# Input-projection matmuls moved into the block-attention loop, and memory attention moved behind it

## The chip, the cores and the metric

The kernel runs on all 8 cores of one Trainium2 chip, one batch row per core, with no exchange between cores. The metric is the device time of the slowest core in microseconds (us). Engines: PE is TensorE (matmuls, result in PSUM banks ps0 to ps7), ACT is ScalarE, DVE is VectorE, POOL is GpSimd, SP is SyncE. Each engine works through its own instructions in the order in which they were recorded.

## The reference, cut to what matters

```
proj = x @ w_in                       # 1024 -> 5120 columns
x_m, z_m, q_a, k_a, v_a, z_a, q_c, z_c = split(proj)
out_m = mLSTM(x_m)                * silu(z_m)   # 1024 wide
out_a = moba_attention(q_a,k_a,v_a) * silu(z_a) # 512 wide, 4 heads
out_c = softmax(q_c k_mem^T) v_mem  * silu(z_c) # 512 wide, 4 heads, 256 memory tokens
y = layer_norm(alpha * x + concat(out_m, out_a, out_c) @ w_out)
```

Per core x is 2048 tokens by 1024. MoBA (block attention) gives each query its own causal block of 256 keys and the three best past blocks.

## The kernel before

Everything is held feature-major in one SBUF arena: the transposed input `xT`, and `cat`, 16 chunks of 128 features by 2048 tokens that collect the gated group outputs. The program is a row of stages with a barrier (every engine waits for every other) between them:

1. **Constants and tables.** POOL builds masks and then issues the DMAs of positions, weights and `xT`; SP issues six small parameter loads (`normg` and `skip` among them).
2. **Memory attention.** Projections `qc` and the gate of `cat` 12 to 15 (256 matmuls of 128x512), keys and values of the memory, then 16 rounds of scores, Exp, weighted sum, Ln and Exp for the reciprocal of the denominator.
3. **MoBA projection.** Four weight blocks are loaded after the barrier; 64 tiles (q, v, k, gate) of 8 matmuls each. Then block means, top-3 selection and transposes.
4. **MoBA loop** (L477 to L551): 144 items, 36 per head; 20 of them per head carry a selection mask matmul (`esel`, 8 rows), and every 3rd, 7th, 11th or 15th closes a group of 512 queries. For item idx the recording order is: scores of item idx+3, one dummy matmul `warm` into ps5 (`ND_MOBA = 1`), Exp of item idx on ACT, the weighted sum (`va` x Exp, into ps6) on PE, the sum of Exp on DVE. A closing item adds an f32 matmul with ones (ps7), Ln, a copy of ps6 and an Exp on ACT, and two multiplies on DVE. The scores use ps0 to ps4 in turn (`NB = 5`).
5. **mLSTM projection.** After the barrier, `xm` (two weight blocks), then the gates of `cat` 0 to 3 and 4 to 7 by `ev_silu` (128 matmuls each).
6. Convolution, mLSTM, output projection, LayerNorm.

A helper `S.add` records each operation with what it reads and writes; it turns them into semaphore waits that stand ahead of the operation on its engine, and never reorders. L232 (`mm`), L235 (`act`), L238 (`dma`), L294 and L296 (`copy_evac`, ACT and DVE in turn) are helpers, so most instructions carry their lines.

Of the kernel before, what the change touches and what calls it, by code (L numbers as in the profile page):

```python
# [13 lines left out]
P = 128  # L14
# [123 lines left out]
def build_nc(debug=False):  # L138
# [37 lines left out]
    with ExitStack() as es:  # L176
# [28 lines left out]
        def sb(name, shape, dt):  # L205
            return es.enter_context(nc.sbuf_tensor(name, shape, dt))
# [30 lines left out]
        def dma(q, out, in_, reads, writes):  # L237
            S.add(q, lambda e: e.dma_start(out=out, in_=in_), reads, writes, dma=True)  # L238
# [90 lines left out]
        assert o <= ARENA_BYTES

        dma('pool', wA[:], w_in_v[:, :, 4096:4608], [], ['wA'])
        for j in range(1, 4):
            dma('pool', xT[:, :, j * 512:(j + 1) * 512], xT_v[:, :, j * 512:(j + 1) * 512], [], [('xT', j)])
        dma('pool', wB[:], w_in_v[:, :, 4608:5120], [], ['wB'])
        dma('pool', wC[:], w_kv_v[:, :, 0:512], [], ['wC'])
        dma('pool', memT[:], memT_v, [], ['memT'])
        dma('pool', wD[:], w_kv_v[:, :, 512:1024], [], ['wD'])

        def ev_qc(c, j, pst, pkey):
            copy_evac(qc[:, c, j * 512:(j + 1) * 512], pst[:], [pkey], [('qc', c, j)])  # L340
# [9 lines left out]
        for h in range(4):  # L350
            b = next_bank(0, 4)
            for kc in range(8):
                mm(ps[b][:, 0:256], wC[:, kc, h * P:(h + 1) * P], memT[:, kc, :], kc == 0, kc == 7, ['wC', 'memT'], [('ps', b)])
            copy_evac(kmT[:, h, :], ps[b][:, 0:256], [('ps', b)], ['kmT'])
        for mc in range(2):
            b = next_bank(0, 4)
            for kc in range(8):
                mm(ps[b][:], memT[:, kc, mc * P:(mc + 1) * P], wD[:, kc, :], kc == 0, kc == 7, ['wD', 'memT'], [('ps', b)])
            copy_evac(vm[:, mc, :], ps[b][:], [('ps', b)], ['vm'])


        it = 0
        for h in range(4):
            for j in range(4):
                buf = it % 2
                bS = 0 + 2 * (it % 2)
                bo = 4 + (it % 2)
                bd = 6 + (it % 2)
                it += 1
                for mc in range(2):  # L370
                    mm(ps[bS + mc][:], kmT[:, h, mc * P:(mc + 1) * P], qc[:, h, j * 512:(j + 1) * 512], True, True,
                       ['kmT', ('qc', h, j)], [('ps', bS + mc)])
                for mc in range(2):
                    act(Eb[:, buf, mc, :], ps[bS + mc][:], AF.Exp, [('ps', bS + mc)], [('Eb', buf, mc)], scale=SC128)
                for mc in range(2):
                    mm(ps[bo][:], vm[:, mc, h * P:(h + 1) * P], Eb[:, buf, mc, :], mc == 0, mc == 1,
                       ['vm', ('Eb', buf, mc)], [('ps', bo)])
                for mc in range(2):
                    mm(ps[bd][:], onesb[:], Eb[:, buf, mc, :], mc == 0, mc == 1, ['onesb', ('Eb', buf, mc)], [('ps', bd)])
                act(rden[:, buf, :], ps[bd][:], AF.Ln, [('ps', bd)], [('rden', buf)])  # L380
                act(rden[:, buf, :], rden[:, buf, :], AF.Exp, [('rden', buf)], [('rden', buf)], scale=-1.0)
                dstc = cat[:, 12 + h, j * 512:(j + 1) * 512]
                S.add('dve', lambda e, buf=buf, dstc=dstc: e.tensor_tensor(t2b[:, buf, :], rden[:, buf, :], dstc, ALU.mult),
                      [('rden', buf), ('cat', 12 + h, j)], [('t2b', buf)])
                S.add('dve', lambda e, buf=buf, bo=bo, dstc=dstc: e.tensor_tensor(dstc, ps[bo][:], t2b[:, buf, :], ALU.mult),
                      [('ps', bo), ('t2b', buf)], [('cat', 12 + h, j)])
        S.barrier()

        o = OFF_R
        wA = view(o, [P, 8, 512]); o += 8192  # L390
# [7 lines left out]
        Ebuf = view(o, [P, 6, 512]); o += 6144  # L398
# [15 lines left out]
        dma('pool', wB[:], w_in_v[:, :, 3072:3584], [], ['wB'])  # L414
        dma('pool', wC[:], w_in_v[:, :, 2560:3072], [], ['wC'])
        dma('pool', wD[:], w_in_v[:, :, 3584:4096], [], ['wD'])
        rr2 = [0]

        def ev_rot(dst, name):
# [22 lines left out]
            S.add('act', lambda e, i=i, b=b: e.copy(va[:, i, :], ps[b][:]), [('ps', b)], [('va', i)])  # L442

        evq, evk, evz = ev_rot(qa, 'qa'), ev_rot(ka, 'ka'), ev_silu(8)
        for c in range(4):
            for j in range(4):
                fm_tile(wA, 'wA', evq, c, j)
                va_tile(c * 4 + j)
# [24 lines left out]
        for h in range(4):  # L473
            for T in range(4):
# [7 lines left out]
        def warm(nd):  # L482
            for _ in range(nd):
                mm(ps[5][:], ident[:], triAB[:], True, True, ['ident', 'triAB'], [('ps', 5)])

        def scores(idx):
            kind, h, T, n, half = items[idx]
# [28 lines left out]
        for idx, (kind, h, T, n, half) in enumerate(items):  # L516
            if idx + LA < len(items):
                scores(idx + LA)
            warm(ND_MOBA)
            b = idx % NB  # L520
            ke = idx % NB
            fi = fin % 2
# [10 lines left out]
            else:  # L533
                for hf in range(2):
# [379 lines left out]
```

How the kernel before makes its waits and increments, by code:

```python
                def body(engine, ops=ops):  # L126
                    for waits, fn, inc in ops:
                        for k, v in waits:
                            engine.wait_ge(sem[k], v)
                        if fn is not None:
                            ins = fn(engine)
                            ins.then_inc(sem[inc[0]], inc[1])
```

## Time and profile before

| | |
|---|---|
| runs | 1129.83 and 1168.86 us, median 1149.34 us |
| profiled execution | 1127.22 us, span 1125.7 us on the slowest core |
| spans of the 8 cores | 1103.7 to 1125.7 us |
| busy, share of the span | PE 74%, DVE 44%, ACT 37%, POOL 16% |

A busy PE is not a PE at its peak: matmul ends are modelled, and the granted clock changes. The rows below give, for each stretch, what each engine did and which granted clock (as a share of 2.4 GHz) PE had.

### The profile page before, as it was taken

What the parts mean: (1) busy time and instruction counts of PE and PEld (TensorE: products, weight loads), DVE (VectorE), ACT (ScalarE), POOL (GpSimd) and SP (SyncE); (2) the same over time, 40 slices, a digit from 0 to 9 for tenths busy, and PEclk for the clock granted to TensorE, in tenths of its full rate; (3) what the DMA queues carried; (4) which work ended last, traced back from release to release, by engine and by line L of the source; (5) the groups of instructions that cost most, each with busy time, mean ns of one, the idle gap of its engine ahead of it and who ended that gap; (6) DMA issues with size and microseconds to landing.
All of it is one profiled execution on the core that took longest, in us unless ns stands there. A gap on an engine that the chain in (4) does not pass through costs nothing.

```text
span 1125.7 us, 13515 instructions; the slowest of 8 cores (1103.7 to 1125.7 us)
## 1 busy us (share of the span) xinstructions
PE 833.7 (74%) x3753; PEld 367.3 (33%) x3812; DVE 499.7 (44%) x1052; ACT 416.0 (37%) x815; POOL 181.4 (16%) x149
## 2 busy tenths in 40 slices
PE   0995437999289797876799989665566656569994
PEld 0442113444132222321344435332332323234442
DVE  3303413655744555664120020178575767534443
ACT  1235611111063444554113354355554555522221
POOL 6000011333100000001000000000020202136665
PEclk9999967999686978998899998767656665569998
DMA  9940073000000000000622010000000008024442
GB/s 135 156 65 1 0 99 51 1 1 1 1 1 0 1 1 1 1 1 10 94 38 38 1 60 1 1 1 1 1 1 1 1 1 133 18 94 145 155 150 94
DMA packets 26649, 43.73 MB, mean 39 GB/s; under 512 B 1744, under 2 KB 19280, under 8 KB 26448
## 3 DMA queue, kind: packets, MB, share of 16 engines
q0 software_dynamic: 20368, 23.33, 14.1%
q1 hardware_dynamic: 6208, 19.53, 5.0%
q8 instruction: 33, 0.54, 0.2%
q14 instruction: 40, 0.33, 0.1%
HBM read 56.75 MB, written 8.39 MB: 58 GB/s over the span
## 4 chain that ended last, share of the span: by engine, by line
PE 62%; DVE 12%; ACT 10%; issue 9%; DMA 4%; POOL 2%; DVEq 1%; ACTq 0%; POOLq 0%
PE ps L232 60%; ACT arena L235 8%; DMA arena<-w_in 4%; DVE arena L731 2%; PE ps L773 1%; DVE arena L778 1%; DVE arena L531 1%; DVE arena L723 1%; ACT arena L741 1%; DVE arena L452 1%; DVE arena L744 1%; DVE arena L698 1%; DVE arena L693 1%; DVE arena L538 1%; ACT arena L734 1%
## 5 line engine op out<-in xcount | busy, mean ns | idle before, releaser
L232 PE MATMUL ps<-arena 128*128 128x512 bf16 (+4 forms) x3198 | 724.9, 374 | 219.5 <-DMA arena<-w_in 64.1
L232 PEld LDWEIGHTS ps<-arena 128*128 128x128 bf16 (+2 forms) x3248 | 320.4, 107 | 581.7 <-issue 330.0
L235 ACT ACTIVATE arena<-ps 128x512 bf16<-128x512 f32 (+1 forms) x274 | 154.3, 598 | 221.1 <-PE ps L232 214.4
L235 ACT ACTIVATE arena<-arena 128x256 bf16<-128x256 f32 (+6 forms) x138 | 85.3, 654 | 115.9 <-DVE arena L832 90.6
L296 DVE CAST arena<-ps 128x512 bf16<-128x512 f32 (+2 forms) x67 | 41.1, 620 | 141.0 <-PE ps L232 138.7
L531 DVE TENSOR_TENSOR arena<-arena 128x512 f32<-128x512 f32 x112 | 77.5, 692 | 30.6 <-ACT arena L235 21.5
L294 ACT CAST arena<-ps 128x512 bf16<-128x512 f32 (+2 forms) x67 | 34.8, 529 | 103.9 <-PE ps L232 96.6
L232 PE MATMUL ps<-triAB,ident 128*128 128x512 bf16 (+1 forms) x200 | 71.9, 386 | 0.4 <-issue 0.3
L734 ACT CAST arena<-arena 128x257 bf16<-128x257 f32 x120 | 47.7, 409 | 65.5 <-DVE arena L731 53.3
L782 POOL TENSOR_TENSOR arena<-arena 128x512 bf16<-128x512 f32 x32 | 36.3, 1155 | 202.0 <-DVE arena L778 201.9
L427 POOL TENSOR_TENSOR arena<-arena 128x512 bf16<-128x512 f32 x32 | 40.4, 1263 | 94.8 <-DVE arena L426 94.8
L424 DVE TENSOR_TENSOR arena<-ps,arena 128x512 f32<-128x512 f32 x32 | 22.1, 692 | 66.3 <-PE ps L232 66.3
L731 DVE SCALAR_TENSOR_TENSOR arena<-arena,ps 128x257 f32<-128x257 f32 x112 | 48.6, 476 | 0.2
L839 POOL TENSOR_TENSOR arena<-arena 128x1024 f32<-128x1024 f32 x16 | 37.6, 2348 | 46.4 <-ACT arena L235 46.4
L773 PE MATMUL ps<-ident,arena 128*128 128x128 bf16 x128 | 20.4, 269 | 32.3 <-ACT arena L235 25.7
L828 DVE SCALAR_TENSOR_TENSOR arena<-arena,ps 128x512 f32<-128x512 f32 x32 | 22.0, 688 | 47.6 <-PE ps L232 47.6
L778 DVE SCALAR_TENSOR_TENSOR arena<-ps,normg_s,arena 128x512 f32<-128x512 bf16 x32 | 24.0, 751 | 37.2 <-PE ps L232 27.6
L238 POOL DMA_DIRECT2D arena<-w_in x10 | 8.9, 897 | 195.0 <-issue 129.9
L232 PE MATMUL ps<-arena,esel 8*128 8x512 bf16 (+1 forms) x96 | 38.8, 404 | 0.3
L596 POOL MEMSET arena<- 128x24 bf16 x1 | 0.1, 141 | 240.7 <-DVE arena L550 240.7
L840 POOL TENSOR_TENSOR arena<-arena 128x1024 f32<-128x1024 f32 x16 | 37.6, 2349 | 2.4 <-POOL arena L839 0.2
L548 DVE TENSOR_TENSOR arena<-arena 128x512 f32<-128x512 f32 x16 | 11.1, 693 | 56.5 <-ACT arena L235 56.5
(105 smaller groups left out, 502.6 us busy)
## 6 DMA issues: line engine op xcount, KB each, us to landing
arena<-w_in POOLq DMA_DIRECT2D x10, 1024.0 KB, 13.8
arena<-x SPq DMA_DIRECT2D x16, 512.0 KB, 4.0
y<-arena SPq DMA_DIRECT2D x16, 512.0 KB, 2.9
arena<-xT POOLq DMA_DIRECT2D x4, 1024.0 KB, 21.6
arena<-w_out POOLq DMA_DIRECT2D x4, 1024.0 KB, 18.3
arena<-w_kv POOLq DMA_DIRECT2D x2, 1024.0 KB, 46.3
arena<-pos POOLq DMA_DIRECT2D x1, 1024.0 KB, 5.6
arena<-memT POOLq DMA_DIRECT2D x1, 512.0 KB, 46.3
```

The costliest lines, as they stand in the source:

```text
L232: S.add('pe', lambda e: e.matmul(out, lhsT, rhs, start=start, stop=stop), reads, writes)
L235: S.add(eng, lambda e: e.activation(out=out, in_=in_, func=func, **kw), reads, writes)
L294: S.add('act', lambda e: e.copy(dst_ap, src_ap), reads, writes)
L296: S.add('dve', lambda e: e.tensor_copy(dst_ap, src_ap), reads, writes)
L427: S.add('pool', lambda e: e.tensor_tensor(dst[:, c, sl], rt1[:, k, :], rt2[:, k, :], ALU.add), [('rt1', k), ('rt2', k, 0), ('rt2', k, 1)], ...
L531: S.add('dve', lambda e, ke=ke, fi=fi: e.tensor_tensor(Esum[:, fi, :], Esum[:, fi, :], Ebuf[:, ke, :], ALU.add), [('E', ke), ('Esum', fi)] ...
L731: S.add('dve', lambda e, dc=dc, bD=bD: e.scalar_tensor_tensor(C32[:, dc, 0:257], C32[:, dc, 0:257], gdec[:, col:col + 1], ps[bD][:, 0:257] ...
L734: S.add('act', lambda e, dc=dc: e.copy(Cbf[:, i % 2, dc, 0:257], C32[:, dc, 0:257]), [('C32', dc)], [('Cbf', i % 2, dc)])
L778: S.add('dve', lambda e, ec=ec, c=c, pv=pv: e.scalar_tensor_tensor(tg[:, ec, :].rearrange("p (ci t) -> p ci t", ci=4), pv, normg[:, c:c + ...
L782: S.add('pool', lambda e, ec=ec, c=c: e.tensor_tensor(cat[:, c, gsl], tg[:, ec, :], cat[:, c, gsl], ALU.mult), [('tg', ec), ('cat', c, g4) ...
L839: S.add('pool', lambda e, k=k: e.tensor_tensor(yb[:, k, :], yb[:, k, :], lngb, ALU.mult), [('yb', k), 'lngb'], [('yb', k)])
L840: S.add('pool', lambda e, k=k: e.tensor_tensor(yb[:, k, :], yb[:, k, :], lnbb, ALU.add), [('yb', k), 'lnbb'], [('yb', k)])
```

## The change: what it does, and the diff

Stage 2 is taken apart. The `qc` projection, the gate of `cat` 12 to 15, and the gate of `cat` 0 to 3 from stage 5 become 48 fill units of 8 matmuls; the MoBA loop issues three of these matmuls per item in place of the dummy, into ps4 and ps5 in turn, so units are finished during the first 128 of 144 items. The first 32 units alternate `qc` and gate; the third weight block reloads `wA`. A gate unit is evicted with Tanh on ACT and one `scalar_tensor_tensor` on DVE, (1 + tanh(z/2)) * z, which is 2 silu(z); the factor 2 is taken back in `normg`, `skipv` (two POOL operations at the start) and a bias ln(0.5) in the memory attention's Exp. `qc` units go through `copy_evac`. Scores now use four banks. Stage 2's remainder (memory keys and values, 16 rounds) stands after the MoBA loop with its loads behind a barrier of its own, and stage 3 comes first. In stage 3 the tiles run tokens first (`j` outer).

```diff
+        S.add(G, lambda e: e.memset(lnhalf[:], float(np.log(0.5))), [], ['lnhalf'])
+        S.add(G, lambda e: e.tensor_scalar(normg[:, 0:4], normg[:, 0:4], 0.5, None, ALU.mult), ['normg'], ['normg'])
+        S.add(G, lambda e: e.tensor_scalar(skipv[:, 0:4], skipv[:, 0:4], 0.5, None, ALU.mult), ['skipv'], ['skipv'])
...
-        inproj_fm(wA, 'wA', ev_qc, jouter=True)
-        inproj_fm(wB, 'wB', ev_silu(12))
...
+        for j in range(1, 4):
+            dma('pool', xT[:, :, j * 512:(j + 1) * 512], xT_v[:, :, j * 512:(j + 1) * 512], [], [('xT', j)])
...
-        for c in range(4):
-            for j in range(4):
+        for j in range(4):
+            for c in range(4):
...
-        NB = 5
-        ND_MOBA = 1
+        NB = 4
...
+        def fill(nmm):
+            for _ in range(nmm):
...
+                wbuf, wkey, kind, cbase, c, j = fill_units[fstate['u']]
+                if fstate['u'] == nfirst and fstate['kc'] == 0:
+                    dma('pool', wA[:], w_in_v[:, :, 1024:1536], [], ['wA'])
+                b = 4 + (fstate['u'] % 2)
+                kc = fstate['kc']
+                mm(ps[b][:], wbuf[:, kc, c * P:(c + 1) * P], xT[:, kc, j * 512:(j + 1) * 512], kc == 0, kc == 7,
+                   [wkey, ('xT', j)], [('ps', b)])
+                fstate['kc'] += 1
+                if fstate['kc'] == 8:
...
+                    if kind == 'qc':
+                        copy_evac(qc[:, c, sl], ps[b][:], [('ps', b)], [('qc', c, j), 'wC', 'wD'])
+                    else:
...
+                        act(thb[:, k, :], ps[b][:], AF.Tanh, [('ps', b)], [('thb', k)], scale=0.5)
+                        S.add('dve', lambda e, k=k, b=b, cc=cbase + c, sl=sl: e.scalar_tensor_tensor(
+                            cat[:, cc, sl], thb[:, k, :], 1.0, ps[b][:], ALU.add, ALU.mult),
+                            [('thb', k), ('ps', b)], [('cat', cbase + c, j)])
...
-            warm(ND_MOBA)
+            fill(3)
...
+        fill(10 ** 6)
+        S.barrier()
...
+        dma('pool', wC[:], w_kv_v[:, :, 0:512], [], ['wC'])
+        dma('pool', memT[:], memT_v, [], ['memT'])
+        dma('pool', wD[:], w_kv_v[:, :, 512:1024], [], ['wD'])
...
+                act(rden[:, buf, :], rden[:, buf, :], AF.Exp, [('rden', buf), 'lnhalf'], [('rden', buf)], scale=-1.0, bias=lnhalf[:, 0:1])
...
-        inproj_fm(wA, 'wA', ev_silu(0))
-        inproj_fm(wB, 'wB', ev_silu(4))
+        dma('pool', wA[:], w_in_v[:, :, 1536:2048], [], ['wA'])
+        inproj_fm(wA, 'wA', ev_silu(4))
```

How the order moves on two engines. PE in the MoBA loop of the kernel before, items 3 and 4 of the second group (ps5 takes the dummies, ps6 the weighted sums, the other banks the scores):

```order
L232 MATMUL ps2<-arena 128x512
L232 MATMUL ps2<-triAB,ident 128x256
L232 MATMUL ps5<-triAB,ident 128x512
L232 MATMUL ps6<-arena 128x512
L232 MATMUL ps3<-arena 128x512
L232 MATMUL ps3<-triAB,ident 128x256
L232 MATMUL ps5<-triAB,ident 128x512
L232 MATMUL ps6<-arena 128x512
```

PE at the same place in the changed kernel (ps4 and ps5 take the fill units):

```order
L233 MATMUL ps3<-arena 128x512
L233 MATMUL ps3<-triAB,ident 128x256
L233 MATMUL ps5<-arena 128x512 x3
L233 MATMUL ps6<-arena 128x512
L233 MATMUL ps0<-arena 128x512
L233 MATMUL ps0<-triAB,ident 128x256
L233 MATMUL ps5<-arena 128x512
L233 MATMUL ps4<-arena 128x512 x2
L233 MATMUL ps6<-arena 128x512
```

The dummy between the scores and the weighted sum has become three fill matmuls; in the second item the first of them ends the gate unit in ps5.

ACT from the loop's first Exp on, before (ps7 is the Ln of a closing item, the copy of ps6 and the Exp on the arena follow it):

```order
L235 ACTIVATE arena<-ps0 128x512
L235 ACTIVATE arena<-ps1 128x512
L235 ACTIVATE arena<-ps2 128x512
L235 ACTIVATE arena<-ps7 128x512
L546 COPY arena<-ps6 128x512
L235 ACTIVATE arena<-arena 128x512
L235 ACTIVATE arena<-ps3 128x512
L235 ACTIVATE arena<-ps4 128x512
L235 ACTIVATE arena<-ps0 128x512
L235 ACTIVATE arena<-ps1 128x512
```

ACT in the changed kernel (the row on ps5 is the Tanh of that gate unit, the cast from ps4 the copy of a `qc` unit, the rows on ps0 to ps3 are the items' Exp):

```order
L236 ACTIVATE arena<-ps2 128x512
L236 ACTIVATE arena<-ps7 128x512
L527 COPY arena<-ps6 128x512
L236 ACTIVATE arena<-arena 128x512
L236 ACTIVATE arena<-ps3 128x512
L236 ACTIVATE arena<-ps0 128x512
L236 ACTIVATE arena<-ps5 128x512
L236 ACTIVATE arena<-ps1 128x512
L236 ACTIVATE arena<-ps2 128x512
L298 CAST arena<-ps4 128x512
L236 ACTIVATE arena<-ps3 128x512
```

The Tanh stands ahead of the Exp (on ps1) whose result PE's weighted sum of the same item reads, and the copy ahead of the Exp on ps3.

## Rows read from the trace of the kernel before

**Rows 1.** The page: span, and the chain's shares.

```profile
span 1125.7 us, 13515 instructions; the slowest of 8 cores (1103.7 to 1125.7 us)
PE 62%; DVE 12%; ACT 10%; issue 9%; DMA 4%; POOL 2%; DVEq 1%; ACTq 0%; POOLq 0%
```

**Rows 2.** Chain of waits in order of time: start, length, engine, name, line.

```profile
25.83 12.94 PE ps L232 x49
...
152.77 25.84 DMA arena<-w_in
178.75 8.09 PE ps L232 x25
186.90 10.74 PE ps L232 x49
...
284.02 1.04 PE ps L232 x4
...
313.39 1.93 PE ps L232 x7
...
530.09 11.03 DMA arena<-w_in
541.25 3.15 PE ps L232 x7
...
653.09 1.04 PE ps L232 x4
```

**Rows 3.** Windows of the MoBA loop: busy (count) of PE, PEld, DVE, ACT, POOL; clock, DMA.

```profile
313.50:527.00 213.50, 179.40 (x643) 59.90 (x654) 117.38 (x190) 105.04 (x194) 0.00 (x0) 0.87 0.00 1
332.00:347.00 15.00, 14.85 (x49) 4.40 (x50) 8.28 (x14) 5.46 (x11) 0.00 (x0) 0.77 0.00 1
347.00:368.50 21.50, 19.95 (x50) 5.12 (x52) 10.72 (x16) 9.35 (x17) 0.00 (x0) 0.60 0.00 1
```

**Rows 4.** Waits of PE in the loop: who for whom, us in total, times, longest.

```profile
PE ps L232 <- ACT arena L235: 25.0, 15, 2.2
PE ps L232 <- DVE arena L538: 6.3, 8, 1.6
```

**Rows 5.** Timeline, a plain, a masked and a diagonal item at full clock.

```profile
374.35 0.59 PE L232 MATMUL ps<-arena 128*128 128x512 bf16 x2 [1.90 <-ACT arena L235]
...
375.00 0.59 PE L232 MATMUL ps<-arena 128*128 128x512 bf16 x2
...
449.54 0.59 PE L232 MATMUL ps<-arena 128*128 128x512 bf16 x2
...
450.61 0.59 PE L232 MATMUL ps<-arena 128*128 128x512 bf16 x2
...
452.75 0.59 PE L232 MATMUL ps<-arena 128*128 128x512 bf16 x2
...
453.83 0.49 PE L232 MATMUL ps<-arena 128*128 128x512 bf16 x2 [0.16 <-issue]
```

**Rows 6.** Timeline, the closing item of a group and the next group's start.

```profile
443.83 0.38 PE L232 MATMUL ps<-arena 128*128 128x256 bf16 x2
444.05 1.02 PE L232 MATMUL ps<-arena,ones 128*128 128x512 f32 x2
444.91 0.38 PE L232 MATMUL ps<-arena 128*128 128x512 bf16 x1
445.17 0.60 ACT L235 ACTIVATE arena<-ps 128x512 f32<-128x512 f32 x1 [3.80 <-PE ps L232]
445.66 0.58 ACT L546 COPY arena<-ps 128x512 f32<-128x512 f32 x1
...
446.66 2.55 ACT L235 ACTIVATE arena<-ps 128x512 bf16<-128x512 f32 x5
447.40 0.59 PE L232 MATMUL ps<-arena 128*128 128x512 bf16 x2 [1.48 <-ACT arena L235]
```

**Rows 7.** Timeline of ACT: the first, third and fourth table loads, with neighbours.

```profile
24.04 1.28 ACT L235 ACT_TABLE_LOAD   x1 [24.04 <-DVE arena L308]
...
182.41 1.28 ACT L235 ACT_TABLE_LOAD   x1 [12.91 <-PE ps L232]
...
312.12 2.09 ACT L471 COPY arena<-ps 8x1024 bf16<-8x1024 bf16 x2 [0.21 <-PE ps L469]
314.23 1.28 ACT L235 ACT_TABLE_LOAD   x1
315.52 1.57 ACT L235 ACTIVATE arena<-ps 128x512 bf16<-128x512 f32 x3
```

**Rows 8.** Groups by shape on ACT: count, busy us, mean ns.

```profile
L235 ACT ACTIVATE arena<-ps 128x512 bf16<-128x512 f32 x240 | 134.9, 602 | 144.5 <-PE ps L232 139.0 <-DVE arena L531 5.1 <-ACT arena L235 0.2
L235 ACT ACTIVATE arena<-ps,convb_s 128x512 bf16<-128x512 f32 x32 | 22.0, 687 | 10.6 <-PE ps L232 7.2 <-DVE arena L622 3.3
```

**Rows 9.** Start of the kernel: one DMA's landing after issue, and SP, POOL rows.

```profile
skip_s<-skip SPq DMA_DIRECT2D x1, 4.0 KB, 8.7
...
3.35 0.43 SPq L238 DMA_DIRECT2D skip_s<-skip  x1
4.16 0.20 POOL L254 MEMSET U<- 128x128 f32 x1
12.07 0.90 POOL L238 DMA_DIRECT2D arena<-w_in  x1
```

**Rows 10.** After the first barrier: four weight loads and the matmuls each lets start.

```profile
150.17 3.50 POOL L238 DMA_DIRECT2D arena<-w_in  x4 [129.63 <-issue]
158.58 3.57 PE L232 MATMUL ps<-arena 128*128 128x512 bf16 x8 [13.49 <-DMA arena<-w_in]
...
178.75 3.57 PE L232 MATMUL ps<-arena 128*128 128x512 bf16 x8 [3.03 <-DMA arena<-w_in]
```

**Rows 11.** Weight load alone; memory attention's first score and last multiply; loop's last multiply.

```profile
arena<-w_in POOLq DMA_DIRECT2D x1, 1024.0 KB, 8.1
...
91.27 0.38 PE L232 MATMUL ps<-arena 128*128 128x512 bf16 x1 [0.66 <-ACT arena L294]
...
147.67 0.69 DVE L385 TENSOR_TENSOR arena<-ps,arena 128x512 bf16<-128x512 f32 x1
...
528.52 0.69 DVE L550 TENSOR_TENSOR arena<-arena 128x512 bf16<-128x512 f32 x1
```

**Rows 12.** Window of the memory attention's rounds, columns as in the loop's windows.

```profile
91.00:148.00 57.00, 25.30 (x93) 8.17 (x95) 21.80 (x32) 36.72 (x66) 0.00 (x0) 0.99 0.00 1
```

More of the change, by code:

```diff
@@ L346, in ev_silu @@
             return f
-        inproj_fm(wA, 'wA', ev_qc, jouter=True)
-        inproj_fm(wB, 'wB', ev_silu(12))
[L350 to L363, printed above, removed]
-            for j in range(4):
[L365 to L387, printed above, removed]
         o = OFF_R
@@ L444, in build_nc @@
         evq, evk, evz = ev_rot(qa, 'qa'), ev_rot(ka, 'ka'), ev_silu(8)
-        for c in range(4):
-            for j in range(4):
+        for j in range(4):
+            for c in range(4):
                 fm_tile(wA, 'wA', evq, c, j)
-                va_tile(c * 4 + j)
+                va_tile(j * 4 + c)
                 fm_tile(wC, 'wC', evk, c, j)
@@ L478, in build_nc, with add_fill_group @@
                 items.append(('n', h, T, 2 * T + 1, 0))
[L479 to L484 removed]
+        NB = 4
+        fill_units = []
+        def add_fill_group(wbuf, wkey, kind, cbase):
+            for j in range(4):
+                for c in range(4):
+                    fill_units.append((wbuf, wkey, kind, cbase, c, j))
+        add_fill_group(wA, 'wA', 'qc', 0)
+        add_fill_group(wB, 'wB', 'z', 12)
+        g1, g2 = fill_units[:16], fill_units[16:]
+        fill_units = [u for pair in zip(g1, g2) for u in pair]
+        nfirst = len(fill_units)
+        add_fill_group(wA, 'wA', 'z', 0)
+        fstate = {'u': 0, 'kc': 0, 'n': 0}
+        def fill(nmm):
+            for _ in range(nmm):
+                if fstate['u'] >= len(fill_units):
+                    return
+                wbuf, wkey, kind, cbase, c, j = fill_units[fstate['u']]
[7 more added lines that the diff above has]
+                if fstate['kc'] == 8:
+                    sl = slice(j * 512, (j + 1) * 512)
+                    if kind == 'qc':
+                        copy_evac(qc[:, c, sl], ps[b][:], [('ps', b)], [('qc', c, j), 'wC', 'wD'])
+                    else:
+                        k = fstate['n'] % 2
+                        fstate['n'] += 1
+                        act(thb[:, k, :], ps[b][:], AF.Tanh, [('ps', b)], [('thb', k)], scale=0.5)
+                        S.add('dve', lambda e, k=k, b=b, cc=cbase + c, sl=sl: e.scalar_tensor_tensor(
+                            cat[:, cc, sl], thb[:, k, :], 1.0, ps[b][:], ALU.add, ALU.mult),
+                            [('thb', k), ('ps', b)], [('cat', cbase + c, j)])
+                    fstate['kc'] = 0
+                    fstate['u'] += 1
+        dma('pool', wA[:], w_in_v[:, :, 4096:4608], [], ['wA'])
+        dma('pool', wB[:], w_in_v[:, :, 4608:5120], [], ['wB'])
         def scores(idx):
@@ L551, in build_nc @@
                       [('osb', fi), ('t2c', fi)], [ck])
+        fill(10 ** 6)
+        S.barrier()
+        o = OFF_R
+        wC = view(o, [P, 8, 512]); o += 8192
+        wD = view(o, [P, 8, 512]); o += 8192
+        o += 16384
+        memT = view(o, [P, 8, 256]); o += 4096
+        kmT = view(o, [P, 4, 256]); o += 2048
+        vm = view(o, [P, 2, 512]); o += 2048
+        Eb = view(o, [P, 2, 2, 512]); o += 4096
+        rden = view(o, [P, 2, 512], F32); o += 4096
+        t2b = view(o, [P, 2, 512], F32); o += 4096
@@ new lines, in build_nc @@
+        assert o <= ARENA_BYTES
+        dma('pool', wC[:], w_kv_v[:, :, 0:512], [], ['wC'])
+        dma('pool', memT[:], memT_v, [], ['memT'])
+        dma('pool', wD[:], w_kv_v[:, :, 512:1024], [], ['wD'])
+        for h in range(4):
+            b = next_bank(0, 4)
+            for kc in range(8):
+                mm(ps[b][:, 0:256], wC[:, kc, h * P:(h + 1) * P], memT[:, kc, :], kc == 0, kc == 7, ['wC', 'memT'], [('ps', b)])
+            copy_evac(kmT[:, h, :], ps[b][:, 0:256], [('ps', b)], ['kmT'])
@@ new lines, in build_nc @@
+        for mc in range(2):
+            b = next_bank(0, 4)
+            for kc in range(8):
+                mm(ps[b][:], memT[:, kc, mc * P:(mc + 1) * P], wD[:, kc, :], kc == 0, kc == 7, ['wD', 'memT'], [('ps', b)])
+            copy_evac(vm[:, mc, :], ps[b][:], [('ps', b)], ['vm'])
+        it = 0
+        for h in range(4):
+            for j in range(4):
+                buf = it % 2
+                bS = 0 + 2 * (it % 2)
+                bo = 4 + (it % 2)
+                bd = 6 + (it % 2)
+                it += 1
+                for mc in range(2):
+                    mm(ps[bS + mc][:], kmT[:, h, mc * P:(mc + 1) * P], qc[:, h, j * 512:(j + 1) * 512], True, True,
+                       ['kmT', ('qc', h, j)], [('ps', bS + mc)])
+                for mc in range(2):
+                    act(Eb[:, buf, mc, :], ps[bS + mc][:], AF.Exp, [('ps', bS + mc)], [('Eb', buf, mc)], scale=SC128)
+                for mc in range(2):
+                    mm(ps[bo][:], vm[:, mc, h * P:(h + 1) * P], Eb[:, buf, mc, :], mc == 0, mc == 1,
+                       ['vm', ('Eb', buf, mc)], [('ps', bo)])
+                for mc in range(2):
+                    mm(ps[bd][:], onesb[:], Eb[:, buf, mc, :], mc == 0, mc == 1, ['onesb', ('Eb', buf, mc)], [('ps', bd)])
+                act(rden[:, buf, :], ps[bd][:], AF.Ln, [('ps', bd)], [('rden', buf)])
+                act(rden[:, buf, :], rden[:, buf, :], AF.Exp, [('rden', buf), 'lnhalf'], [('rden', buf)], scale=-1.0, bias=lnhalf[:, 0:1])
+                dstc = cat[:, 12 + h, j * 512:(j + 1) * 512]
+                S.add('dve', lambda e, buf=buf, dstc=dstc: e.tensor_tensor(t2b[:, buf, :], rden[:, buf, :], dstc, ALU.mult),
+                      [('rden', buf), ('cat', 12 + h, j)], [('t2b', buf)])
+                S.add('dve', lambda e, buf=buf, bo=bo, dstc=dstc: e.tensor_tensor(dstc, ps[bo][:], t2b[:, buf, :], ALU.mult),
+                      [('ps', bo), ('t2b', buf)], [('cat', 12 + h, j)])
```

29 lines of the change are left out of this document (4 added, 25 removed).

## The prediction

> **What bounds the kernel now.** I read the chain of waits first: PE holds 62% of the span [rows 1], so it is a PE program with gaps. In order of time [rows 2] it gives the stages. Memory attention's projection starts at 25.8 us and its last multiply ends at 148.4 [rows 11]. Then nothing but DMA: 152.8 to 178.6. The MoBA projection runs from there to 285.1 at 49 matmuls per 10.74 us, 0.219 us each. The selection takes 28.3 us to the loop's first matmul at 313.4. The loop ends with the multiply at 528.5 + 0.7 = 529.2 [rows 11]. Loads follow until 541.25, the mLSTM projection until 654.1 (112.9 us for 512 matmuls), and 471.6 us of untouched work until 1125.7.
>
> Next the loop, 215.8 us, because nearly all of the change lands there. PE waits 25.0 us for ACT, 15 times, and 6.3 us for DVE [rows 4]; the mean granted clock is 0.87 and one stretch has 0.60 while PE counts as 93% busy [rows 3]. At full clock a plain item repeats after 0.65 us, a masked one after 1.07 and a diagonal one after 1.08 [rows 5]. A closing item has 2.5 matmuls of 512 columns in halves and dummy, its two weighted sums and 0.86 us of f32 matmul [rows 6]: about 1.72. Per head: 4 x 0.65 + 20 x 1.07 + 4 x 0.77 (diagonals without mask, one esel half and its gaps less) + 4 x 1.07 + 4 x 1.72 = 38.3, times 4 = 153 us. So 215.8 = 153 + 31.3 waits + about 28 of half clock (0.13 x 213.5 is also 28 [rows 3]) + 3.5 of edges. **The loop is PE streaming plus waits at group ends, not idle time waiting to be filled**: only 31 us of it is PE idle.
>
> **Start.** POOL now scales normg and skip before it issues positions and weights. skip is issued at 3.35 and lands 8.7 us later, at 12.05; POOL would be at this point at 4.16 [rows 9]. All its later issues come 7.9 us later, wA lands at 33.7 instead of 25.8. MoBA's four weights are then queued one behind the other; they land 6.7 us apart (158.58 to 178.75 for three more [rows 10]), the fourth at 53.8. From the fourth weight on the projection takes 106.3 us before (178.75 to 285.1 [rows 2]), now too: 160.1. The xT pieces come behind wD at 6.7 us each; 13 tiles of the first quarter at 1.75 us cover the first of them, so they cost nothing, and without this cover a piece would cost up to 6.7. The stage ends **125.0 us earlier** than before. Selection is as before, 28.3.
>
> **The loop, added matmuls.** Out: 144 dummies of 0.22 = 31.6. In: 384 fill matmuls of 0.219 = 84.1. Streaming 153 - 31.6 + 84.1 = 205.5.
>
> **The loop, what the fill units make ACT do.** The order on ACT puts Tanh (or the cast of a qc unit) ahead of the Exp of the same item, and the next thing on PE after the fills is the weighted sum that needs this Exp. So the three items of lookahead do not help: when a unit ends, PE goes idle until ACT has started (0.27 us after the f32 matmul's streaming end, 444.05 + 0.85 to 445.17), run Tanh (next start 0.50 later), run Exp (0.60) and handed back (0.14, from 446.66 + 0.60 to 447.40) [rows 6]: 1.51 us, less on average one fill matmul that still follows in the item: 1.3 us. A unit ends so 32 times with Tanh and 8 times with a cast on ACT (8 casts go to DVE and do not hold PE).
>
> Added to this come table loads. In the built program of the change ACT's stream in the loop has 29 of them, against 1: 14 directly before a Tanh, 14 directly before a Ln. One takes 1.28 us, and it begins after the wait of the operation it serves, not during it: at 24.04 when DVE had released it, at 182.41 when PE had [rows 7]. So it lies on the path. Tanh: 18 x 1.3 + 14 x (1.3 + 1.28) = 59.5. Casts: 8 x 1.3 = 10.4.
>
> Group ends: PE's wait for ACT shrinks by two matmuls of cover, 25.0 - 16 x 0.43 = 18; 14 loads before Ln add 17.9, to 36. DVE's 6.3 I leave. The reload of wA is queued behind PE's last use; alone such a load needs 0.9 to issue within 8.1 to land [rows 11], and the unit in between lasts some 5 to 6: 3 us of wait, between 0 and 9. Sum at full clock: 205.5 + 36 + 6.3 + 59.5 + 10.4 + 3 + 3.5 = **324**.
>
> The clock in the new loop is not in this trace; bounds: none lost, as in the memory attention, where PE is busy for 44% and the clock is 0.99 [rows 12]; or 0.80, worse than the loop's mean, as between 332 and 347 with 0.77 [rows 3], which adds 0.2 x 405 = 81. Its nearest row is the loop itself, 28 us lost. I take 28, since the waits of over 2 us grow from some 15 to 28 while the stream between them becomes denser. **Loop: 352 us, 136 more than before.** DVE gets 32 multiplies and 8 casts of 0.7 on top of 117 us [rows 3], in 352 us: nothing. ACT gets about 60 on top of 105: nothing by itself.
>
> **Behind the loop.** Memory keys and values now wait for their own loads: 0.9 us to the issue, 8.4 for the first weight, half of 6.7 for memT, 6.7 for wD [rows 10], then 16 matmuls, 3.5: 22.9 us. The 16 rounds took 57.1 (91.27 to 148.4 [rows 11]); 1.3 of table load fall away since Ln and Exp are already loaded; the bias operand makes an activation of this shape 85 ns dearer [rows 8], 16 times 1.4: 57.2. Then the loads of mLSTM, 12.0 as before, its projection without 128 matmuls: 112.9 - 28.0 = 84.9, and 471.6 unchanged (wA's reload behind the first weight block is hidden by 28 us of the second). One barrier with an exposed load is thus kept for each that goes.
>
> **Sum.** 160.1 + 28.3 + 352 + 22.9 + 57.2 + 12.0 + 84.9 + 471.6 = 1189 us of span, against 1125.7; with 1.5 us around the span (1127.2 for the profiled execution) **1191 us**. The profiled execution agrees with the lower of the two runs shown (1129.8); the median, 1149.3, holds one of 1168.9, and I compare with 1127.2. Without the loop everything is 837; the change breaks even where the loop takes 289.
>
> **Two rules of the skill.** At 314.23 the load begins 0.02 us after the copy before it ends and the Exp starts 1.29 us later [rows 7], so a switch costs 1.29 here. The Trainium skill, "ScalarE: Activation LUTs", section "What ACT_TABLE_LOAD costs", counts a drain of about 1.38 us to each switch, 2.66 in all. By that the sum would be 28 x 1.38 = 39 us higher, an estimate of 1230; the trace shows no such drain, and I stay with the row.
>
> **Rivals.** *A, as above*: 1191, chance 0.47.
>
> *B, the fills hold the clock.* In the projections 49 matmuls in a row never leave 0.219 us, the full clock, and from the cold start at 541.25 only 7 matmuls are slow [rows 2]. If the fills do the same to the loop, its 28 us of half clock go: 837 + 324 = 1161, 1163 with the edges. Against it: the drops of the loop come with group-end waits, and the change has more long waits. Chance 0.20. The Trainium skill has this as a rule in "TensorE: Matmul & The Clock Gate", section "Loop structure matters more than you think": matmuls kept back to back stay warm, waits between them let the clock drop. By that rule it is the waits that decide, which the fills do not remove.
>
> *C, the table loads are hidden*: if ACT loads while it waits for PE, 28 x 1.28 = 36 us go, the loop is 288 to 316, the kernel 1127 to 1155; with half the clock loss 1141. Against it are both rows of the load behind a wait [rows 7]. Chance 0.13.
>
> *D, faster: the stalls are absorbed.* If the lookahead did cover Tanh and casts (Exp of this item done before the unit ends), 59.5 + 10.4 go and with them the lost clock: loop 254, kernel 1093. It decides from a loop under 289 - 22.5 = 266. For it speaks that ACT is only half busy in the loop [rows 3]; against it the recorded order on an engine that does not overtake. Chance 0.09.
>
> *E, the clock falls further*: 28 long waits at the clock of 0.80, loop 405, kernel 1243. Chance 0.11.
>
> **Numbers.** Two per cent, 22.5 us, is about what a measurement can tell. Faster needs under 1104.7: D, 0.08. Within: most of C and what of D or B is a little off, 0.15. Slower: the rest, 0.77. The range leaves out D and the upper half of E: 1115 to 1232.
>
> **What would show it.** Loop near 350 us against 215.8; PE's waits for ACT in it over 120 us, in some 40 waits beside the group ends; 29 table loads, each behind a wait; a weighted sum that starts about 1.5 us (2.8 with a load) after the last matmul of a gate unit. First projection matmul near 34, MoBA projection ended near 160. It would be wrong if PE's waits in the loop stay near 31 us, if the loads begin during ACT's waits, or if the clock in the loop is under 0.85.

## The result and the profile after

The changed kernel takes 1221.7 us (median of 11 runs) against 1127.2 (10 runs): ratio 1.085, 95% interval 1.081 to 1.090, slower. The forecast was 1191 us and slower; 1221.7 lies inside the range of 1115 to 1232. The profiled execution took 1221.4 us. Here and below a time is the median of all runs, while a ratio (against the kernel before, run beside it), and the time of the version with the fills behind the loop, go by the runs in which no group of cores ran at a lower clock than the rest.

The page after, to be set beside [rows 1] (the last row is the group of table loads: count, busy us and mean ns, idle time before them and its releaser):

```profile
span 1219.8 us, 13274 instructions; the slowest of 8 cores (1201.3 to 1219.8 us)
PE 59%; ACT 13%; issue 10%; DVE 9%; DMA 5%; POOL 1%; ACTq 0%; DVEq 0%; SPq 0%; POOLq 0%
...
L236 ACT ACT_TABLE_LOAD x33 | 42.3, 1283 | 121.7 <-PE ps L233 88.3
```

ACT's share of the chain grew from 10% to 13%, and 33 table loads stand where there were 7 in the kernel before, by the same view:

```profile
L235 ACT ACT_TABLE_LOAD x7 | 9.0, 1283 | 40.0 <-DVE arena L308 24.0 <-PE ps L232 14.0 <-DVE arena L757 1.8
```

The chain after, in order of time (start, length, engine, name, line), answers to [rows 2]:

```profile
22.38 28.38 DMA arena<-w_in
50.89 106.27 PE ps L233 x480
...
185.15 6.18 PE ps L233 x22
...
564.13 15.77 DMA arena<-memT
580.04 9.54 PE ps L233 x48
...
663.63 84.68 PE ps L233 x384
```

The table reads the stages from it (us):

| stage | before | forecast | after |
|---|---|---|---|
| end of MoBA projection | 285.1 | 160.1 | 157.2 |
| selection | 28.3 | 28.3 | 28.0 |
| MoBA loop | 215.8 | 352 | 376.9 |
| loop's end to first score of memory attention | | 22.9 | 28.4 |
| 16 rounds of memory attention | 57.1 | 57.2 | 61.2 |
| load gap, mLSTM projection | 12.0, 112.9 | 12.0, 84.9 | 12.0, 84.7 |
| rest | 471.6 | 471.6 | 471.5 |

Before the loop 128 us are won, and in the loop 161 are lost. Behind it 61 us are added (52 forecast), since memory attention now stands there and only 28 us of the mLSTM projection have left. Windows of the changed kernel (busy time and count of PE, PEld, DVE, ACT and POOL, granted clock, share and rate of DMA) answer to [rows 3] and [rows 12]; the middle ones follow the end of the loop's first group:

```profile
185.00:562.00 377.00, 272.20 (x898) 86.72 (x896) 143.22 (x232) 159.74 (x263) 0.87 (x1) 0.80 0.02 3
...
209.00:212.00 3.00, 2.00 (x7) 0.40 (x5) 0.00 (x0) 2.19 (x3) 0.00 (x0) 1.00 0.00 0
212.00:215.00 3.00, 0.00 (x0) 0.00 (x0) 1.68 (x3) 2.97 (x6) 0.00 (x0) 0.66 0.00 0
215.00:218.00 3.00, 2.77 (x7) 0.70 (x8) 2.11 (x4) 2.15 (x5) 0.00 (x0) 0.50 0.00 0
218.00:221.00 3.00, 3.00 (x8) 0.80 (x7) 0.00 (x0) 0.00 (x0) 0.00 (x0) 0.50 0.00 0
...
591.00:650.00 59.00, 31.74 (x94) 9.21 (x94) 20.77 (x30) 36.12 (x63) 0.00 (x0) 0.80 0.00 1
```

The loop's mean clock is 0.80, before it was 0.87. Between 212 and 215 PE does nothing and the grant falls; from 215 to 221 PE counts as 92 to 100% busy and runs at 0.50, which is 1.2 GHz. The busy column hides the loss; the clock column shows it. What PE and ACT did there and around two gate units (start, length, engine, line; idle time before and its releaser in brackets), rows that answer to [rows 6] and [rows 7]:

```profile
198.20 0.81 PE L233 MATMUL ps<-arena 128*128 128x512 bf16 x3
198.66 1.28 ACT L236 ACT_TABLE_LOAD   x1 [1.84 <-PE ps L233]
199.95 1.57 ACT L236 ACTIVATE arena<-ps 128x512 f32<-128x512 f32 x3
201.18 0.48 PE L233 MATMUL ps<-arena 128*128 128x512 bf16 x2 [2.17 <-ACT arena L236]
...
204.24 0.58 ACT L298 CAST arena<-ps 128x512 bf16<-128x512 f32 x1 [2.71 <-PE ps L233]
204.72 1.58 ACT L236 ACTIVATE arena<-ps 128x512 bf16<-128x512 f32 x3
205.47 0.59 PE L233 MATMUL ps<-arena 128*128 128x512 bf16 x2 [1.32 <-ACT arena L236]
...
208.69 1.02 PE L233 MATMUL ps<-arena,ones 128*128 128x512 f32 x2
209.79 1.28 ACT L236 ACT_TABLE_LOAD   x1 [3.49 <-PE ps L233]
...
212.71 1.28 ACT L236 ACT_TABLE_LOAD   x1
214.00 2.56 ACT L236 ACTIVATE arena<-ps 128x512 f32<-128x512 f32 x5
215.23 1.01 PE L233 MATMUL ps<-arena 128*128 128x512 bf16 x2 [4.23 <-ACT arena L236]
...
226.65 2.06 ACT L236 ACTIVATE arena<-ps 128x512 f32<-128x512 f32 x4 [9.07 <-PE ps L233]
227.88 0.59 PE L233 MATMUL ps<-arena 128*128 128x512 bf16 x2 [1.33 <-ACT arena L236]
```

A unit ends in the matmuls at 198.20; ACT, idle until then, begins the load only now, then Tanh, and only then the Exp that the weighted sum at 201.18 reads: 2.17 us of idle PE. A cast costs 1.32, a Tanh without load 1.33, and a group end with two loads, one before its Ln and one before a Tanh that follows, 4.23. Of the 29 loads in the loop 24 begin at the end of a wait of ACT for PE, as the second row below counts. Waits of PE in the loop and of ACT before the loads (us in total, times, longest), to be set beside [rows 4]:

```profile
PE ps L233 <- ACT arena L236: 93.1, 49, 4.3
ACT L236 <- PE ps L233: 87.2, 24, 6.7
PE ps L233 <- DVE arena L519: 8.4, 10, 1.5
```

### The profile page after: what moved, and what is told of

The parts are those of the page before. It is cut to its first block, busy times and chain, and to the rows that moved or that the text cites. A ratio compares the mean times of both kernels' runs of the same rounds, so it can differ in the third digit from the quotient of the medians.

```text
span 1219.8 us, 13274 instructions; the slowest of 8 cores (1201.3 to 1219.8 us)
## 1 busy us (share of the span) xinstructions
PE 855.2 (70%) x3668; PEld 358.4 (29%) x3668; DVE 518.5 (43%) x1084; ACT 444.7 (36%) x841; POOL 180.8 (15%) x152
## 4 chain that ended last, share of the span: by engine, by line
PE 59%; ACT 13%; issue 10%; DVE 9%; DMA 5%; POOL 1%; ACTq 0%; DVEq 0%; SPq 0%; POOLq 0%
PE ps L233 57%; ACT arena L236 9%; DMA arena<-w_in 3%; ACT L236 2%; PE ps L804 1%; DVE arena L762 1%; DMA arena<-memT 1%; DVE arena L809 1%; DVE arena L754 1%; DVE arena L394 1%; ACT arena L772 1%; DVE arena L519 1%; DVE arena L775 1%; DMA skip_s<-skip 1%; DVE arena L729 1%
## 5 line engine op out<-in xcount | busy, mean ns | idle before, releaser
L233 PE MATMUL ps<-arena 128*128 128x512 bf16 (+5 forms) x3248 | 770.5, 388 | 291.9 <-ACT arena L236 121.6
L233 PEld LDWEIGHTS ps<-arena 128*128 128x128 bf16 (+2 forms) x3248 | 317.0, 109 | 704.3 <-issue 479.6
L236 ACT ACTIVATE arena<-ps 128x512 bf16<-128x512 f32 (+1 forms) x274 | 148.7, 598 | 195.4 <-PE ps L233 188.6
L236 ACT ACTIVATE arena<-arena 128x256 bf16<-128x256 f32 (+6 forms) x122 | 75.2, 657 | 113.8 <-DVE arena L863 89.8
L458 DVE SCALAR_TENSOR_TENSOR arena<-arena,ps 128x512 bf16<-128x512 f32 x32 | 22.0, 687 | 93.4 <-ACT arena L236 93.4
L233 PE MATMUL ps<-arena,esel 8*128 8x512 bf16 (+1 forms) x96 | 42.9, 446 | 0.0
```

The lines of the kernel that those rows point to most:

```text
L233: S.add('pe', lambda e: e.matmul(out, lhsT, rhs, start=start, stop=stop), reads, writes)
L236: S.add(eng, lambda e: e.activation(out=out, in_=in_, func=func, **kw), reads, writes)
```

## The experiments

The theory after the result has three parts. Gate and cast work stands ahead of the Exp on ACT, which works in order, and so PE stalls (it waits). The table loads lengthen these stalls. A long stall also costs time after its end, since the matmuls behind it run at a lower clock. The rivals: the added matmuls themselves are the cost, wherever they stand; or the loads alone are it; or the new order of the stages. Behind each measured time stands its ratio to the kernel before, with the 95% interval in brackets.

**Evictions one item later.** A finished unit is evicted behind the Exp and weighted sum of the next item; the matmuls stay, and of the 29 loads in the loop 27 (the order sets how often the table changes).

```diff
-                    act(thb[:, k, :], ps[b][:], AF.Tanh, ...)
+                    pend.append((cur, (kind, cbase, c, j, b)))
...
+            flush_evict(idx, 1)    # at the end of item idx: units that ended in the item before
```

> The changed kernel, but a finished fill unit's Tanh or copy is recorded one item later, behind the Exp of the next item; same matmuls, same table loads where the order asks for them. Theory A (PE idles because Tanh and copies stand ahead of the Exp that the same item's weighted sum needs): PE's waits in the MoBA loop fall from 101 us to about 45 (group ends 36, DVE 8), the loop from 377 to 257 at full clock, up to 295 with a clock of 0.87; kernel 1101 to 1139 us. Rival (the fill matmuls and ACT's extra work cost the same wherever they are recorded): the loop stays within 20 us of 377, the kernel above 1195 us.

Measured: 1137.8 us, 1.010 (1.007 to 1.013), near the upper end of the forecast. Loop 295.7 instead of 377. Its window:

```profile
188.00:483.70 295.70, 239.94 (x878) 84.92 (x896) 142.55 (x232) 157.06 (x261) 0.88 (x1) 0.86 0.03 4
```

PE's waits for ACT in it (us in total, times, longest):

```profile
PE ps L233 <- ACT arena L236: 45.4, 19, 5.0
```

The timeline of the same gate unit as above:

```profile
198.79 1.23 PE L233 MATMUL ps<-arena 128*128 128x512 bf16 x5
199.25 1.28 ACT L236 ACT_TABLE_LOAD   x1 [0.87 <-PE ps L233]
200.19 1.24 PE L233 MATMUL ps<-arena 128*128 128x512 bf16 x4
200.55 1.57 ACT L236 ACTIVATE arena<-ps 128x512 f32<-128x512 f32 x3
```

The load still runs, and PE goes on beside it. With the same 384 matmuls and nearly the same loads the loop is 81 us shorter: that much was the price of the place in ACT's order.

**No loads.** The gate's function is one of the loaded set.

```diff
-                        act(thb[:, k, :], ps[b][:], AF.Tanh, ...)
+                        act(thb[:, k, :], ps[b][:], AF.Exp, ...)
```

> The changed kernel with Exp in place of Tanh, at the same places (so the gates of cat 0 to 3 and 12 to 15 hold other values): ACT then needs no table load inside the loop beyond the first. Theory A (each load lies on PE's path): 28 loads of 1.28 us go, 36 us, and with them up to 20 us of half clock; kernel 1165 to 1186 us, PE's waits in the loop near 65 us. Rival (loads are hidden in ACT's waits): within 6 us of the changed kernel, above 1212 us.

Measured: 1153.5 us, 1.017 (1.010 to 1.024). The loop:

```profile
186.80:497.60 310.80, 234.07 (x896) 80.04 (x894) 142.78 (x232) 123.17 (x234) 0.88 (x1) 0.93 0.03 4
```

PE's waits for ACT in it:

```profile
PE ps L233 <- ACT arena L236: 57.8, 48, 2.0
```

48 waits for ACT remain, none above 2.0 us, and the clock is 0.93. The gain, 68 us, is more than was expected (36 to 57): 28 loads of 1.28 are 36 us, PE's waits are 28 us shorter in all, and the rest goes with the clock. That the loads are dear because they make each stall long, and the clock falls with long stalls, fits these numbers; no run changes the length of the stalls alone.

**Both edits.** The diff is that of the two above.

> The changed kernel with both edits together: evictions one item later, and Exp in place of Tanh (other values in those gates), so no loads. Later evictions alone took 84 us off, no loads alone 68. Theory A (the loads before Tanh only cost while Tanh is on PE's path, so the two gains overlap by 14 loads and their clock): PE's waits in the loop 30 to 35 us, clock 0.93, loop near 258 as with DVE copies; kernel 1100 to 1108 us. Rival (two separate costs that add up): 1070 us.

Measured: 1102.8 us, 0.978 (0.970 to 0.985). Loop 255.4:

```profile
188.50:443.90 255.40, 220.65 (x896) 80.94 (x896) 141.18 (x232) 123.06 (x235) 0.88 (x1) 0.95 0.03 5
```

PE's waits for ACT in it:

```profile
PE ps L233 <- ACT arena L236: 22.0, 16, 2.3
```

The single edits won 81 and 66 us in the loop, together 122 and not 147, as they must if both shorten the same stalls. With both edits the loop costs 40 us more than before. The added matmuls (84.1 less 31.6 of dummies) would be 52, so the rival that they are the cost explains no more than this part of the 161.

**Gate by Silu, later and in one piece.** From the later eviction: units are only copied, by DVE; Silu follows as 8 operations of 128x2048 in the load gap behind the loop. The factor 2 and its three corrections go.

```diff
-                act(thb[:, k, :], ps[b][:], AF.Tanh, ...)
+                S.add('dve', lambda e: e.tensor_copy(cat[:, cbase + c, sl], ps[b][:]), ...)
...
+        for cc in (12, 13, 14, 15, 0, 1, 2, 3):
+            act(cat[:, cc, :], cat[:, cc, :], AF.Silu, ...)
```

> Fill units stay in the loop, but all 48 are copied out by DVE, one item later; the gates get their Silu in 8 ACT operations of 128x2048 while the memory weights are loaded, so no Tanh, no table load in the loop, no halved scales at the start and no bias. Theory A: PE's waits in the loop 18 + 6 + 3 us, loop 236 us at full clock to 266 at 0.87; the start 8 us earlier, memory attention back to 57; kernel 1068 to 1098 us. Rival (the denser stream of fill matmuls itself takes the clock down): the loop's clock stays at 0.80 or under, loop 295, kernel near 1127 us.

Measured: 1094.5 us, 0.966 (0.962 to 0.970). Loop 258.0 at 0.93. Windows of the loop and of memory attention's rounds:

```profile
178.50:436.50 258.00, 220.69 (x878) 81.61 (x894) 145.17 (x240) 107.45 (x194) 0.88 (x1) 0.93 0.03 5
...
465.00:524.00 59.00, 29.48 (x93) 8.75 (x95) 21.80 (x32) 36.70 (x66) 0.00 (x0) 0.88 0.00 0
```

The timeline of the gap, the Silu batch and the PE row after it:

```profile
438.54 14.50 ACT L236 ACTIVATE arena<-arena 128x2048 bf16<-128x2048 bf16 x8
...
454.90 5.18 PE L233 MATMUL ps<-arena 128*128 128x256 bf16 x32 [21.80 <-DMA arena<-memT]
```

14.5 us of Silu lie wholly beside the loads that PE awaits anyway. Memory attention takes 59 us at clock 0.88 here though it has no bias operand, against 57.1 before at 0.99: so not all of its extra time after the change comes from the bias operand.

**Loads inside the loop.** In addition the memory's weights are loaded into `wB` and `wA` as the loop leaves them, `memT` at the loop's start; Silu of `cat` 0 to 3 moves to the mLSTM gap.

```diff
+                    dma('pool', wB[:], w_kv_v[:, :, 0:512], [], ['wB'])      # at unit 32
+                dma('pool', wA[:], w_kv_v[:, :, 512:1024], [], ['wA'])       # after the last unit
```

> The version with DVE copies and batched Silu, and the memory weights loaded during the loop (into wB and wA as the fill units leave them, memT at the start of the loop); the Silu of cat 0 to 3 moves into the mLSTM load gap. The gap of 28.8 us between loop and memory attention shrinks to 11 (four Silu of 1.9 us, two table loads, 9 us of matmuls beside them): kernel 1070 to 1082 us against 1094. Rival (the transfers in the loop disturb it, or the gap is set by ACT): 1088 or more.

Measured: 1080.7 us, 0.958 (0.949 to 0.967). From the loop's end to the first score 12.6 us instead of 28.9 in the version without these loads; loop 258.5.

**Three groups in sequence.** `qc` first, then the gate of `cat` 12 to 15, then `cat` 0 to 3, so that `wA` is free at unit 16 and its reload has 16 units of cover.

```diff
-        fill_units = [u for pair in zip(g1, g2) for u in pair]
-                if fstate['u'] == nfirst and fstate['kc'] == 0:
+                if fstate['u'] == 16 and fstate['kc'] == 0:
```

> As the version with the memory weights loaded in the loop, but the three groups of fill units run one after the other in place of qc and gate units in turn, so that wA is reloaded while 16 units read wB. The PE wait of 11 us for that reload in the loop goes: 6 to 11 us less than that version, 1062 to 1075 us. Rival (the reload was beside other waits): the same time within 3 us.

Measured: **1069.0 us, 0.948 (0.941 to 0.955)**, the best version, 58 us under the kernel before and 153 under the change. Loop 249.0, 9.5 shorter. PE's wait for the reload of `wA`, 5.5 us in the version before it (the expectation says 11), is gone. The loop and its last items, which have no fill:

```profile
179.40:428.40 249.00, 217.05 (x878) 80.37 (x894) 145.29 (x240) 107.44 (x194) 2.63 (x3) 0.96 0.09 13
...
406.00:424.00 18.00, 16.89 (x42) 3.66 (x41) 11.20 (x18) 7.34 (x13) 0.00 (x0) 0.54 0.32 52
```

Over the whole loop the clock is 0.96; its tail, where no item has matmuls from the units, runs at 0.54, although PE counts as 94% busy.

**Fills behind the loop.** The stage order stays, but no unit's matmul stands in the loop.

```diff
-            fill(3)
```

> The changed kernel with the 384 fill matmuls taken out of the loop and issued in one piece between the loop and its barrier; stage order as changed, no dummies. Theory A (interleaving costs, the stage order does not): loop 160 us at full clock (122 of matmuls, 28 + 6 of waits, 3.5 of edges), up to 188 with the clock of before; the fills 84 us plus some 8 for the reload of wA; kernel 1095 to 1123 us. Rival (the new stage order with its exposed loads is what costs): above 1180 us.

Measured: 1174.0 us (1185.4 over all four runs), 1.036 (1.029 to 1.044): between the two forecasts, a miss of both. The loop, expected to take 160 to 188, took 228.8 at clock 0.64. This edit also leaves it without a dummy, and the next two runs ask whether that is why:

```profile
184.50:413.30 228.80, 188.54 (x501) 50.45 (x511) 117.33 (x190) 105.84 (x191) 0.00 (x0) 0.64 0.00 1
```

**The kernel before without dummies.**

```diff
-        ND_MOBA = 1
+        ND_MOBA = 0
```

> The kernel before without its 144 dummy matmuls. Theory K (in the loop it is the matmuls between scores and weighted sums, dummies or fills, that keep the granted clock up): the clock in the loop falls from 0.87 to 0.60 to 0.75, and although 32 us of matmuls are gone the loop takes 215 to 231 us; kernel 1127 to 1142 us. Rival (the loop without fills that ran at 0.64 lost its clock by its place or its four banks): clock 0.87, loop near 185 us, kernel near 1097 us.

Measured: 1139.7 us, 1.013 (1.009 to 1.016). Its loop:

```profile
316.00:544.00 228.00, 188.22 (x512) 50.24 (x510) 118.44 (x192) 106.61 (x194) 0.00 (x0) 0.66 0.00 1
```

144 matmuls fewer, and the loop is 12 us longer: they hold the clock, 0.66 without and 0.87 with them [rows 3].

**Fills behind the loop, dummy in it.**

```diff
+            mm(ps[5][:], ident[:], triAB[:], True, True, ['ident', 'triAB'], [('ps', 5)])
```

> The changed kernel with all fill matmuls between the loop and its barrier, as in the run with the fills after the loop, and one dummy matmul per item in the loop as in the kernel before. Theory K: the loop's clock is back at 0.85 to 0.90, the loop at 205 to 225 us, the fills 98 us; kernel 1145 to 1170 us, faster than without the dummies (1185). Rival: the dummies only add 32 us of work at whatever clock; kernel above 1190 us.

Measured: 1150.2 us, 1.020 (1.012 to 1.027). Loop and fills:

```profile
184.00:397.00 213.00, 180.20 (x656) 59.79 (x656) 117.37 (x190) 105.99 (x192) 0.00 (x0) 0.88 0.00 1
397.00:495.00 98.00, 88.98 (x386) 35.78 (x385) 28.13 (x41) 26.09 (x43) 0.87 (x1) 0.97 0.07 11
```

The loop is back at its old time and clock (215.5 and 0.87 before), though it stands earlier and its scores use four banks: neither shows as a cost. With the fills apart, the change as a whole costs 2.0% (1.2 to 2.7): stage order, reload and later loads come to no more than that. Loop and fills apart take 311 us; interleaved as in the change 377, interleaved as in the best version 249. The same idea loses 66 us or gains 62, by how the units are evicted and, in the best version, in which order they run.

**A dummy in the tail.** In the best version the last 16 items get one dummy each; it overwrites the bank of the last unit before that is copied out, so one tile of the gate holds other values.

```diff
+            if fstate['u'] < len(fill_units):
                 fill(3, idx)
+            else:
+                mm(ps[5][:], ident[:], triAB[:], True, True, ['ident', 'triAB'], [('ps', 5)])
```

> The version with the three groups in turn, and one dummy matmul per item in the last 16 items, which have no fill left and run at a clock of 0.54 there (1.50 us per masked item). Theory K: these items return to full clock and 1.07 us each, 15 x 0.43 = 6 us less: 1060 to 1066 us against 1069. Rival (the wait at the group's start has cost the clock and one dummy does not bring it back): 1.93 us per item, 1071 us or more.

Measured: 1075.1 us, 0.953 (0.946 to 0.959), no gain over 1069.0. The tail, as a window:

```profile
404.00:428.00 24.00, 21.45 (x58) 5.75 (x59) 12.14 (x19) 8.40 (x15) 0.00 (x0) 0.64 0.30 43
```

The timeline of PE, the first dummy after the group's start and the mask matmuls of two items in a row:

```profile
406.21 0.38 PE L233 MATMUL ps<-triAB,ident 128*128 128x512 bf16 x1 [3.50 <-DVE arena L439]
...
414.49 0.60 PE L233 MATMUL ps<-arena,esel 8*128 8x512 bf16 x1
416.42 0.60 PE L233 MATMUL ps<-arena,esel 8*128 8x512 bf16 x1
```

1.93 us from item to item: the dummy only lengthens the tail while the clock is low. But the edit changed a second thing. This dummy has to wait until DVE has copied the last unit out of its bank, 3.50 us, where PE in the best version waits 1.80 us at the same place (at 405.46). So the run does not tell what a dummy without that wait would do, and why one dummy keeps the clock in the earlier loop and does not bring it back here is open.

**The loops side by side.** PE waits are in us, with the number of those over 2 us in brackets. Lost clock is (1 - clock) x length; the remainder is length less waits less lost clock.

| kernel | loop | PE waits (over 2 us) | clock | lost clock | remainder |
|---|---|---|---|---|---|
| before | 215.5 | 32.8 (1) | 0.87 | 28 | 155 |
| after | 377.0 | 101.5 (22) | 0.80 | 75 | 200 |
| evicted later | 295.7 | 50.5 (14) | 0.86 | 41 | 204 |
| no loads | 310.8 | 73.4 (1) | 0.93 | 22 | 216 |
| both | 255.4 | 31.5 (2) | 0.95 | 13 | 211 |
| Silu batch | 258.0 | 33.2 (1) | 0.93 | 18 | 207 |
| three groups | 249.0 | 27.9 (0) | 0.96 | 10 | 211 |

The remainder stays between 200 and 216 wherever the fills are in the loop: the added matmuls cost about what was forecast (209 with the edges), and the differences between these loops lie almost wholly in waits and clock. The sums are good to about 8 us, for a wait at a low clock counts in both columns.

## Why the prediction was right, and where it was off

- **Start and MoBA projection**: 157.2 against 160.1. The two scalings on POOL wait 7.2 us for DMAs and push all its loads back, as worked out; the weights landed 2 to 3 us earlier than forecast (first matmul at 31.93 against 33.7). The rows (start, length, engine, line; idle time before and its releaser):

```profile
10.23 0.22 POOL L256 TENSOR_SCALAR normg_s<-normg_s 128x4 f32<-128x4 f32 x1 [5.97 <-DMA normg_s<-normg]
11.70 0.22 POOL L257 TENSOR_SCALAR skip_s<-skip_s 128x4 f32<-128x4 f32 x1 [1.24 <-DMA skip_s<-skip]
...
31.93 3.57 PE L233 MATMUL ps<-arena 128*128 128x512 bf16 x8 [31.93 <-DMA arena<-w_in]
```

- **The mechanism in the loop** was right: 1.3 us for a unit's end without a load (1.32 and 1.33 seen), and 29 loads in the loop, 24 of them behind a wait. Its size was a little high: waits of 101.5 against 115 forecast (36 + 6.3 + 59.5 + 10.4 + 3). At the unit with a load 2.17 was seen against 2.58, and the reload of `wA`, put at 3 us, cost no wait of PE, since a wait for ACT (2.81 us at 405.11) and matmuls at the low clock gave it time to land. In the kernel with later evictions PE waits 3.4 us for the same reload, in the other versions with the units in this order 4.5 to 6.4. The sign "over 120 us" for ACT's share was set above the forecast's own 106; 93.1 in 49 waits was measured.
- **The mis-sized term is the clock.** The prediction has 28 us of it, between bounds of 0 and 81; 75 us were lost, near the upper bound and at rival E's clock of 0.80 (E's waits were longer, and its kernel 1243 us). Waits and matmuls came out 14 and 9 us under their forecast, which offsets half of the 47 us. So 1221.7 lies nearer to E than to A (1191): the direction and the stalls were foreseen, but that the range holds the time is owed to its width, which took in the lower half of E. One of the prediction's own signs of being wrong came true, a clock in the loop under 0.85.
- **The step behind it** is the reason for taking 28: long waits were priced by the old loop. The prediction counts "some 15" of them over 2 us there, but [rows 4] gives 15 waits of 25.0 us in all, 1.7 each; one is over 2 us. The changed loop has 22. Where the loads are taken out, the waits for ACT stay 48, one wait of PE is over 2 us, and the clock is 0.93. The Trainium skill, "TensorE: Matmul & The Clock Gate", section "Loop structure matters more than you think", names long DMA waits between matmuls as what makes PE go cold; here the waits are for ACT, and the changed loop (22 waits over 2 us, 0.80) and the one without loads (one, 0.93) agree. Waits alone do not set the clock, though. The loops without dummies, with the fills behind the loop and in the kernel before, have 40.1 and 36.5 us of PE waits, 6 and 4 of them over 2 us, hardly more than the 32.8 us of the kernel before, and ran at 0.64 and 0.66.
- **Loop's end to memory attention**: 28.4 against 22.9. `memT` landed 15.77 us after its issue, between two weight blocks; I had 8.4 + 3.4 for both pieces. **Memory attention**: 61.2 against 57.2. The biased Exp takes 721 ns, 92 more than before (85 forecast). The rest goes with the clock, 0.80 against 0.99 [rows 12]. Why it is lower behind the loop was not settled.
- **The rivals**: B (the fills hold the clock) is true of the versions with hardly a wait over 2 us, 0.93 to 0.96, and false of the change, which has 22. C (loads hidden) is refuted twice: 87.2 us of ACT's waits lie directly before loads, and without them the kernel is 68 us faster. D (stalls absorbed: loop 254, kernel 1093) is false of the change, but near what later evictions without loads gave: 255.4 and 1102.8.
- **The drain** of 1.38 us that the Trainium skill, "ScalarE: Activation LUTs", section "What ACT_TABLE_LOAD costs", adds to a switch did not show: the load at 198.66 and the Tanh at 199.95 are 1.29 apart. That its sum, 1230, is nearer to the result is chance: what the sum of the row lacked was lost clock, as above.

## What to carry to other kernels

Filler matmuls are worth their time in a loop that otherwise issues dummies to hold its clock, as this one did, but every finished tile brings an eviction; put it behind the operation that the main chain awaits next, on the engine with room, and without a function that needs another table. Price a stall on PE twice: by its length, and by the clock after it, which the busy columns do not show. Before moving work into a loop, also run it in one piece beside the loop: that third version (1150.2 here) tells what the interleaving itself costs or gives.

## What the runs showed that was not expected

- A loop with 1 matmul of 0.22 us more per item is 12 us shorter, through the clock (0.66 to 0.87). This came up in the run with the fills behind the loop, which had left the dummies out.
- A table load can cost nearly twice its 1.28 us where it lengthens a stall of PE: 28 of them were worth 68 us.
- At the low clock PE shows 94% busy: from 406 to 424 in the best version the mean clock is 0.54 over 18 us of such work.
